# Constant products of TensorE dropped at five places of a two-block transformer kernel

## What was changed

`keep_busy` and its calls are taken out. Every other instruction, wait and buffer stays.

```diff
@@ block tensor
-            def keep_busy(count, scratch=pmod[:, 256:512]):
-                for _ in range(count):
-                    pe.matmul(scratch, ones, kc[:, 0:256], start=True, stop=True)
-
...
             mm.then_inc(ada_done, 1)
-            keep_busy(2, acc[0][:, 0:256])
...
             scores(1)
             for u in range(8):
-                if u >= 6:
-                    keep_busy(1)
                 pe.wait_ge(p_exp, UNITS + u + 1)
...
                 mm.then_inc(o_full, 1)
-            keep_busy(3)
             outputs_transposes(0)
             outputs_transposes(1)
...
-            keep_busy(7, aux2[:, 0:256])
             pe.wait_ge(og_ready, 1)
             pe.matmul(pmod[:, 256:288], tri, sel[:, 0, :], start=True, stop=True)
...
-                if q == PAIRS - 1:
-                    keep_busy(2, aux2[:, 0:256])
                 pe.wait_ge(he_ready, q + 1)
                 turn()
```

## What the kernel has to compute

```
x = first_block(x, c, ...)              # DEPTH = 2 layers
  mod = silu(c) @ ada_w[l] + ada_b[l]
  h = rmsnorm(x, norm_mix[l]) * (1 + sc_m) + sh_m
  proj = h @ w_in[l]                    # the first projection
  ...
second_block(x, ...)
  proj = rms_norm(h, norm1_g) @ w_in
  oa = rms_norm(global_axial_gqa(qa, ka, va), out_norm_a_g)
  ob = rms_norm(longnet_mixture(qb, kb, vb), out_norm_b_g)
  h = h + concat(oa, ob) @ w_out
  # top-1 group, top-2 experts in it; 32 SwiGLU experts, width 512
  h = h + hierarchical_moe(rms_norm(h, norm2_g), router..., w_gate, w_up, w_down)
  return rms_norm(h, final_norm_g)
```

## Where the time went without the edit

| | before |
|---|---|
| time, median of 3 | 1850.94 us |
| profiled execution: time, span | 1853.49 us, 1851.7 us |
| TensorE busy | 1794.5 us (97%) |
| VectorE, ScalarE busy | 882.0 us (48%), 441.3 us (24%) |
| chain that ended last: TensorE, VectorE, DMA, ScalarE | 86%, 6%, 3%, 2% |
| mean granted clock of TensorE | 0.993 |
| granted clock 30 to 34 us, 37 to 42 us, 42 to 50 us | 0.75, 0.50, 0.99 |
| granted clock 1348 to 1354 us, 1354 to 1358 us, 1362 to 1366 us | 1.00, 0.79, 1.00 |

### Its profile

How to read it: one execution, slowest core, us unless ns; L and a number is a source line. 1 busy time by engine, 2 the same in 40 slices (tenths; PEclk the granted TensorE clock), 3 DMA queues, 4 the chain that set the end, 5 groups by cost and what they waited for, 6 DMA issues and landing times.

```text
span 1851.7 us, 24497 instructions
## 1 busy us (share of the span) xinstructions
PE 1794.5 (97%) x10340; PEld 1293.2 (70%) x10340; DVE 882.0 (48%) x1548; ACT 441.3 (24%) x995; POOL 0.8 (0%) x9
## 2 busy tenths in 40 slices
PE   6999999999999999999999999999999999999997
PEld 2477687899999658688889999946854443444432
DVE  4452267467889644237646778635241121111212
ACT  4254121223330254312213332015220100001002
POOL 0000000000000000000000000000000000000000
PEclk8999999999999999999999999999999999999999
DMA  9753364374646574337246446373359999999993
GB/s 388 287 195 124 134 217 148 112 252 138 225 173 257 182 250 171 108 136 273 91 149 215 155 143 219 98 271 137 137 220 428 427 427 428 426 428 428 427 427 132
DMA packets 137596, 443.53 MB, mean 240 GB/s; under 512 B 8848, under 2 KB 58384, under 8 KB 123664
## 3 DMA queue, kind: packets, MB, share of 16 engines
q1 hardware_dynamic: 135200, 438.77, 62.4%
q10 hardware_dynamic: 2288, 3.21, 0.5%
HBM read 440.12 MB, written 1.84 MB: 239 GB/s over the span
## 4 chain that ended last, share of the span: by engine, by line
PE 86%; DVE 6%; DMA 3%; ACT 2%; DVEq 1%; issue 1%; SPq 0%; PEldq 0%; ACTq 0%; PEld 0%
PE acc L787 19%; PE acc L1372 12%; PE acc L1094 10%; PE acc L797 7%; PE aux L1411 6%; PE acc L1355 4%; PE acc L1155 3%; PE acc L1219 3%; PE aux L1155 3%; PE aux L1094 2%; PE aux L711 2%; PE acc L1420 2%; PE pmod L1094 2%; PE aux L1420 2%; DMA ring<-in_ada_first 1%; PE pmod L1155 1%
## 5 line engine op out<-in xcount | busy, mean ns | idle before, releaser
L787 PE MATMUL acc<-hT,ring 128*128 128x256 f32 x1280 | 284.8, 382 | 0.0
L787 PEld LDWEIGHTS acc<-hT,ring 128*128 128x128 f32 x1280 | 242.4, 191 | 39.7 <-issue 7.4
L1372 PE MATMUL acc<-ring,yT 128*64 128x512 f32 x512 | 169.2, 594 | 0.0
L797 PE MATMUL acc<-ring,hT 128*128 128x512 f32 (+1 forms) x352 | 152.1, 590 | 1.0 <-ACT hT L1586 0.8
L2823 DVE TENSOR_TENSOR xT<-xT,acc 128x1024 f32<-128x1024 f32 x17 | 20.8, 1221 | 233.8 <-PE acc L1420 233.8
L797 PEld LDWEIGHTS acc<-ring,hT 128*128 128x128 f32 x352 | 67.2, 193 | 78.6 <-issue 74.0
L1372 PE MATMUL acc<-area,yT 128*64 128x512 f32 x384 | 112.9, 594 | 0.0
L2000 DVE SCALAR_TENSOR_TENSOR ring<-ring,cspread 128x1024 f32<-128x1024 f32 x80 | 93.6, 1221 | 27.3 <-DMA ring<-in_ada_rest 27.3
L1372 PEld LDWEIGHTS acc<-ring,yT 128*64 128x64 f32 x512 | 52.4, 137 | 74.4 <-issue 74.4
L1496 ACT ACTIVATE area<-aux 128x512 f32<-128x512 f32 (+3 forms) x65 | 41.7, 676 | 236.3 <-PE aux L711 230.7
L1094 PE MATMUL acc<-zb,ring 128*128 128x128 f32 x704 | 86.2, 276 | 4.5 <-ACT gates L1496 4.5
(11 more groups left out here) (495 smaller groups left out, 2803.6 us busy)
## 6 DMA issues: line engine op xcount, KB each, us to landing
ring<-in_w_in SPq DMA_DIRECT2D x34, 2048.0 KB, 9.4
ring<-in_ffn_w_up SPq DMA_DIRECT2D x44, 1024.0 KB, 7.7
ring<-in_ada_rest SPq DMA_DIRECT2D x20, 2048.0 KB, 8.2
ring<-in_w_up SPq DMA_DIRECT2D x17, 2048.0 KB, 19.0
ring<-in_w_down SPq DMA_DIRECT2D x17, 2048.0 KB, 18.6
ring<-in_w_gate SPq DMA_DIRECT2D x16, 2048.0 KB, 15.7
area<-in_w_up SPq DMA_DIRECT2D x12, 2048.0 KB, 19.2
area<-in_w_down SPq DMA_DIRECT2D x12, 2048.0 KB, 17.9
```

Source lines behind the costliest of these rows:

```text
L787: mm = pe.matmul(acc[LU.buf[use]][:, SEQ * j:SEQ * j + SEQ], w[:, k, c0:c0 + P], x[:, k, :], start=(k == 0), stop=(k == n - 1))
L797: mm = pe.matmul(acc[LU.buf[use]][:, at:at + width], x[:, k, P * t:P * t + P], w[:, k, :], start=(k == 0), stop=(k == n - 1))
L1372: mm = pe.matmul(dst[CAP * e:CAP * e + CAP, :], xg[:, b, k, CAP * e:CAP * e + CAP], w[:, k, :], start=(k == 0), stop=(k == KT - 1))
```

## Forecast, written ahead of the run

The prediction priced TensorE time given back and TensorE's clock, with the expert stage's chain TensorE alone. Its terms: 1850.9 - 0.1 + 2.3 (1.0 routing, 0.8 attention, 0.3 last pair, 0.2 first projection) = about 1853.1 us, range 1850.3 to 1858.0.

## On the chip

The kernel needs nearly the same time, 0.33% more.

The kernel got slower: 1856.57 us (median of 20 runs, 1850.99 to 1861.39) against 1850.56 us (median of 20, 1848.07 to 1853.86). The ratio is 1.0033, 95% interval 1.0026 to 1.0040, or 6.1 us. The forecast was 1853.1 us (1850.3 to 1858.0), with a time inside 0.2% as the likeliest case.

A forecast was written before the change was run, and what follows sets the result against it.

The forecast's parts named there:

- the likeliest case: Whole kernel: a time within 0.2% of the kernel before, chance 0.56; slower by over 0.2% had 0.38, faster 0.06.
- TensorE time given back is close to nothing: At all places of the dropped products: their successors waited for other engines anyway, so the gain is 0 to 0.2 us.
- The one product ahead of a unit that was priced: Product ahead of the attention's unit 7: the only dropped one on the chain, worth perhaps 0.1 us of gain.
- The clock is the possible loss: TensorE's clock falls to 0.50 after idle stretches; one such fall costs 1.85 us of TensorE work on the path.
- Behind the second attention +0.8 us: Gap grows from 0.4 to 1.8 us; a fall costs the output projection up to 1.8 us in about half the executions.
- Routing +1.0 us: TensorE idles about 5.8 us instead of 2.8; the fall comes sooner, catching counting products and the gather's start: +1.0 us.
- Last pair +0.3 us: In the last pair the gap becomes 1.3 us, with a loss of 0.3 us.
- First projection +0.2 us: The first projection runs at 0.50 from 36 to 42 us in any case; loss 0.2 us.
- The way named for the other side: Clock falls at all four places, 2 x 1.85 us in the routing, 1.85 at each other; time near 1859 us.
- The expert stage cannot absorb this: Expert stage: its chain is TensorE alone, so it cannot absorb the losses, summed with the others to 2.3 us.

## Afterwards

### Why the forecast had the right cause and too small a size

**The main cause.** TensorE's clock was at its lower level (0.50 granted, 1.2 of 2.4 GHz) for longer while it had work on the path, and about half of that loss lies in and behind the second attention. The kernel lost 6.1 us (4.8 to 7.4). Over all executions the mean granted clock went from 0.9954 to 0.9893: by these, some 23 us more at the lower level in each, of which at most half can be lost. With the attention's five products kept and the other eleven dropped, it lost 2.6 us (1.1 to 4.3), so the five are worth about 3.5 us; dropped alone they cost 2.2 us (0.6 to 3.7). In the traces the stretch from the last scores to the output projection took 14.9 us with all five, every time (five traces), and 17.9 and 18.4 us without them, with the clock at 0.50 for 13.7 us. The routing's seven dropped alone cost 1.9 us (0.2 to 3.5).

**"TensorE time given back is close to nothing": right.** The successors of the dropped products had waited for VectorE or ScalarE. The one product ahead of a unit that was priced, at 0.1 us, gave nothing: with the two dropped alone, and the clock at 1.00, the stretch took 14.90 us as before. In the routing the wait ahead of the counting products grew from 2.77 to 5.90 us as the products in it went, and VectorE's chain there was unchanged.

**"The clock is the possible loss": right, and shown apart from the mere presence of instructions.** With all sixteen products at their places but only 4 columns wide the kernel lost 7.6 us (5.2 to 10.0), at least the full loss. The Trainium skill, "TensorE: Matmul & The Clock Gate", Part 1, puts it as "the default state is throttled, and activity releases the throttle"; the run with narrow products agrees, as TensorE had all its instructions there and still was at 0.50 for 17.1 us.

**"Behind the second attention +0.8 us": the step that failed.** It was priced as one fall, worth what the routing's had cost (1.85 us), in half of the executions, caused by the gap of 1.8 us behind the attention. But the two products ahead of units 6 and 7 went as well, and I had counted them only as time. With all five gone the clock fell at 1297 us, between the units and some 7 us ahead of that gap, and stayed down for 13.7 us. With the three in the gap dropped alone there was one fall of 3.4 us and 0.5 us of loss in the stage: that is the effect that I had priced. Measured in the trace after, all sixteen gone: 3.0 us in the stage and 0.5 more at the start of the projection, which began at half clock; with the five dropped alone, 3.5 us in the stage.

**"Routing +1.0 us": the right mechanism, a little too small.** The fall was to come sooner and to catch the counting products and the start of the gather. With the seven products the stage from the router's last product to the first expert product took 11.6 us in three traces, where the fall of 3.4 us lay on the seven themselves, and 13.1 to 13.3 in the other three, where one lay on the gather; without them the clock was at 0.50 for 10.2 us and the stage took 13.6 to 13.9 us each time. Means 12.4 and 13.7 (three traces with no products there), +1.3 us. My view had been the one trace in which the gather was slow anyway, so that a fair part of the loss was invisible in it: the two traces differ by only 0.31 us.

**"Last pair +0.3 us": too small in the traces, not settled in the times.** 9.63 us with the products in six traces; 11.3 us in all three where they were dropped, a step of 1.7 us. Dropped alone they cost 0.4 us (-1.3 to +2.0). With 4-column products in their place it did not come (9.61 us), in one execution; so at this place it is not shown that the products' work holds the clock.

**"First projection +0.2 us": no loss.** Dropped alone these two gave a ratio of 0.9994 (0.9985 to 1.0003). The clock was at 0.50 for 6.8 us at the start of the projection in the three traces without them, in the one with 4 columns and in four of the six with them; in the other two it was there for 3.4 us. That it runs there at 0.50 in any case is so, but not always for as long.

**The likeliest case missed.** The forecast sum was +2.2 us, called mostly inside 0.2%; measured was +6.1 us, 0.33%. The way named for the other side, near 1859 us by falls at all places and a double one in the routing (its five times 1.85 us give 1860), erred by place: the long fall was at the attention. "The expert stage cannot absorb this" held: 448.36 or 448.37 us in every trace.

**What stays open.** The places dropped one by one sum to 2.2 + 1.9 + 0.4 - 1.1 = 3.4 us, against 6.1; with intervals of 1.6 to 1.8 us to either side on each, that is no proof of an interplay, nor against one. After the last pair's down product TensorE's remaining work took 28.0 us in the three traces with the last pair's products dropped, one of them with nothing else dropped, and 25.3 to 27.0 in the six with them. Together with the 1.7 us in the pair those traces are slower by at least 2.7 us there, more than the 2.0 us to which the interval of the times reaches, so it can hardly be what every execution does. Nor is it settled how the attention's loss divides among its five: the two ahead of units 6 and 7 dropped alone cost 2.2 us (0.2 to 4.1) by the times, as much as all five, but their one trace shows no fall; the three behind it cost 0.6 us (-1.1 to +2.2).

### What to carry to other kernels

Constant products that nobody reads cost nothing where their successor waits for another engine, and can hold TensorE's clock; judge them by the granted clock of the dense work that follows, not by the idle gap that they fill. Look at the whole sparse stretch and not only at its longest gap: five small fillers that each look superfluous kept 14 us of work at full clock, and without them the fall began some 7 us ahead of the longest gap. And since falls move from execution to execution, take such a change's price from many times and from a stage in several traces, not from two traces side by side.

### What the runs showed of the hardware

- The clock fell without a long gap. After, no idle stretch of TensorE between 1290 and 1297 us was longer than 1.11 us, and the clock went to 0.50 at 1297 us. What ran was transposes and 64-column products between short waits. It is no certain fall: with the two products ahead of the units dropped alone, the same work with the same waits ran at 1.00 in its one trace.
- In the kernel after, the clock did not rise during the transposes and value products: with TensorE shown busy 2.00 of 2.00 us in several rows at 0.50, it stayed there until the projection's dense products had run for about 1 us (0.84 in the row of 1310 to 1312 us).
- While TensorE still had work to come, stretches at half clock lasted 3.4, 6.8, 10.2, 13.7 and 17.1 us, and lay at different points of the same code: the profiled execution of the kernel before had them at 305 and 888 us, the one after at neither. The Trainium skill, "TensorE: Matmul & The Clock Gate", Part 1, says of a kernel's first matmuls that the number which run at the low clock varies from run to run of the same kernel. The traces show such a variation in the middle of one too: the routing with its seven products took 11.6 us in three executions and 13.1 to 13.3 in three.
